# Expert rows gathered from two tables of 4 KB rows, u two slots ahead of v, instead of one table of 8 KB rows

## What was changed

The two expert tables stay apart in memory. A slot is now filled by two indirect DMAs of 128 rows of 4 KB, u into the first half of the buffer, v into the second. GpSimd issues u of slot s, then v of slot s - 2. The u half waits for the dot of the slot that held it (`dot_ready`), the v half for its matmuls (`v_used`). The dot waits for u alone (`u_in`), the matmuls for v (`v_in`). The special case of the last slot, with its index arithmetic on VectorE, goes.

```diff
+U_LEAD = 2
...
-        def wait_free(eng, at):
+        def wait_free(eng, at, rows_used=None):
             before = at - RING
             if before < 0:
                 return
             if before >= NCH:
-                eng.wait_ge(v_used, before - NCH + 1)
+                eng.wait_ge(rows_used, before - NCH + 1)
             else:
                 eng.wait_ge(pe_used if STREAM[before][2] == "pe" else dve_used, _use_count(before))
...
-            for s in range(SLOTS):
-                at = NCH + s
+            for s in range(SLOTS + U_LEAD):
                 if s == SLOTS // 2:
                     pool.wait_ge(gcol_ready, 1)
                     g.tensor_tensor(gcol_diag[:, :, :], ...)
-                if s % 8 == 0:
-                    pool.wait_ge(idx_ready, s // 8 + 1)
-                wait_free(pool, at)
-                if s == SLOTS - 1:
-                    break
-                g.indirect_dma_start(out=ring[at % RING][:, :], out_offset=None, in_=a["experts"],
-                                     in_offset=bass.IndirectOffsetOnAxis(ap=idx[:, s:s + 1], axis=0),
-                                     ).then_inc(rows_in[s % RING], 16)
-
-            halves = a["experts"].rearrange("e (t d) -> (e t) d", t=2)
-            pool.wait_ge(idx_last_ready, 2)
-            for n, rows_of in enumerate((rows_in[s % RING], v_last_in)):
-                g.indirect_dma_start(out=ring[at % RING][:, n * D:(n + 1) * D], out_offset=None, in_=halves,
-                                     in_offset=bass.IndirectOffsetOnAxis(ap=idx_last[n][:, :], axis=0),
-                                     ).then_inc(rows_of, 16)
+                if s < SLOTS:
+                    if s % 8 == 0:
+                        pool.wait_ge(idx_ready, s // 8 + 1)
+                    wait_free(pool, NCH + s, dot_ready)
+                    g.indirect_dma_start(out=ring[(NCH + s) % RING][:, 0:D], out_offset=None, in_=a["expert_u"],
+                                         in_offset=bass.IndirectOffsetOnAxis(ap=idx[:, s:s + 1], axis=0),
+                                         ).then_inc(u_in[s % RING], 16)
+                r = s - U_LEAD
+                if r >= 0:
+                    wait_free(pool, NCH + r, v_used)
+                    g.indirect_dma_start(out=ring[(NCH + r) % RING][:, D:2 * D], out_offset=None, in_=a["expert_v"],
+                                         in_offset=bass.IndirectOffsetOnAxis(ap=idx[:, r:r + 1], axis=0),
+                                         ).then_inc(v_in[r % RING], 16)
...
             def expert_dot(s):
-                dve.wait_ge(rows_in[s % RING], 16 * (s // RING + 1))
+                dve.wait_ge(u_in[s % RING], 16 * (s // RING + 1))
...
             for s in range(SLOTS):
                 pe.wait_ge(diag_ready, s + 1)
-                if s == SLOTS - 1:
-                    pe.wait_ge(v_last_in, 16)
+                pe.wait_ge(v_in[s % RING], 16 * (s // RING + 1))
...
-        "experts": np.concatenate([peer_u[0], peer_v[0]], axis=1),
+        "expert_u": peer_u[0],
+        "expert_v": peer_v[0],
```

More of the change, by code:

```diff
@@ L292, in build @@
         x_mid_tok = y_tok
-        idx_last = [sb(f"idx_last{n}", [P, 1], U32) for n in range(2)]
         gcol_row = sb("gcol_row", [P, D // 2])
@@ L338, in build @@
         ring_in = [sem(f"ring_in{b}") for b in range(RING)]
-        rows_in = [sem(f"rows_in{b}") for b in range(RING)]
+        u_in = [sem(f"u_in{b}") for b in range(RING)]
+        v_in = [sem(f"v_in{b}") for b in range(RING)]
         pe_used, dve_used, v_used = sem("pe_used"), sem("dve_used"), sem("v_used")
@@ L378, in build @@
         logits_ready, gate_exp, idx_ready = sem("logits_ready"), sem("gate_exp"), sem("idx_ready")
-        idx_last_ready, v_last_in = sem("idx_last_ready"), sem("v_last_in")
         dot_ready, gelu_ready, diag_ready = sem("dot_ready"), sem("gelu_ready"), sem("diag_ready")
@@ L932, in _ @@
                     gate_norm(hg)
[L933 to L938, removed]
                 expert_dot(s)
```

## What the kernel has to compute

```python
def peer_ffn(h, peer_wq, peer_keys, peer_u, peer_v):
    ...
        s_top, i_top = lax.top_k(s, PEER_TOPK)
        cand = s_top[..., 0, :, None] + s_top[..., 1, None, :]
        ...
        best, pos = lax.top_k(cand.reshape(n_tok, PEER_HEADS, PEER_TOPK * PEER_TOPK), PEER_TOPK)
        experts = jnp.take_along_axis(...)
        g = jax.nn.softmax(best, axis=-1).astype(xc.dtype)
        u = peer_u[experts]
        v = peer_v[experts]
        a = jax.nn.gelu(jnp.einsum('thkd,td->thk', u, xc), approximate=False) * g
        return jnp.einsum('thk,thkd->td', a, v)
```

## Baseline

| | |
|---|---|
| time, median of 3 runs | 398.3 us (398.01 to 401.53) |
| the profiled execution: its own time | 400.4 us |
| its span on the slowest core (core 6) | 398.7 us (all cores: 393.7 to 398.7) |
| busy: PE, DVE, POOL, ACT | 251.7, 223.7, 99.5, 71.0 us |
| DMA | 127.08 MB, mean 319 GB/s; the queue of the gathers 67.11 MB |
| chain of waits: DMA, PE, DVE | 52%, 22%, 18% |

### One profiled run, no edit

One profiled execution on the slowest core, in us unless ns is written; L12 is line 12 of the kernel. 1 busy time (PEld: TensorE's weight loads), 2 busy tenths in 40 slices (PEclk: granted clock), 3 DMA queues, 4 the chain that ended last, 5 costly groups with the idle time before them and its releaser, 6 DMA issues.

```text
span 398.7 us, 4462 instructions; the slowest of 8 cores (393.7 to 398.7 us)
## 1 busy us (share of the span) xinstructions
PE 251.7 (63%) x1691; PEld 134.3 (34%) x1691; DVE 223.7 (56%) x544; ACT 71.0 (18%) x178; POOL 99.5 (25%) x88
## 2 busy tenths in 40 slices
PE   3987789569899760696054572645635565656844
PEld 1665577246668760584011110101001000101600
DVE  0334235855637629294699548964489454444454
ACT  3421233022401020023122001200012000000102
POOL 0000004940010000028221632265422544433000
PEclk9998899689899895799565855676555855555776
DMA  7999999999979999999999999999999999999991
GB/s 222 313 329 322 341 332 328 339 328 310 321 219 321 336 346 337 339 339 331 335 306 334 335 343 339 341 334 337 338 330 339 321 339 335 335 332 339 333 309 45
DMA packets 18745, 127.08 MB, mean 319 GB/s; under 512 B 2338, under 2 KB 2850, under 8 KB 4260
## 3 DMA queue, kind: packets, MB, share of 16 engines
q0 software_dynamic: 9360, 67.11, 50.0%
q1 hardware_dynamic: 8784, 59.25, 45.1%
q10 hardware_dynamic: 580, 0.44, 0.4%
HBM read 126.53 MB, written 0.26 MB: 318 GB/s over the span
## 4 chain that ended last, share of the span: by engine, by line
DMA 52%; PE 22%; DVE 18%; issue 5%; POOL 1%; ACT 1%; SPq 1%; DVEq 0%; POOLq 0%
DMA ring<-in_experts,idx 33%; DMA ring<-in_ada_rows 7%; DMA ring<-in_ada_mix 7%; PE ps L1240 5%; PE ps L1060 4%; DMA ring<-in_w_out 4%; DVE ring L710 4%; PE ps L1008 3%; PE ps L962 2%; PE ps L1137 2%; DVE ring L911 1%; POOL ring L477 1%; PE ps L1150 1%; PE ps L1142 1%; PE ps L990 1%
## 5 line engine op out<-in xcount | busy, mean ns | idle before, releaser
L1240 PE MATMUL ps<-ring,diag 128*64 128x512 f32 x256 | 106.0, 946 | 95.9 <-DVE diag L919 95.9
L911 DVE SCALAR_TENSOR_TENSOR ring<-ring,hf_tok 128x1024 f32<-128x1024 f32 x64 | 78.4, 1226 | 68.4 <-DMA ring<-in_experts,idx 68.3
L477 POOL DMA_INDIRECT ring<-in_experts,idx x63 | 73.0, 1158 | 170.2 <-PE ps L1240 97.0
L1240 PEld LDWEIGHTS ps<-ring,diag 128*64 128x64 f32 x256 | 19.6, 189 | 179.0 <-DVE diag L919 173.8
L710 DVE SCALAR_TENSOR_TENSOR ring<-ring,silu_row 128x1024 f32<-128x1024 f32 x32 | 39.9, 1290 | 16.7 <-DMA ring<-in_ada_rows 16.7
L628 ACT ACTIVATE gel<-dot 128x1 f32<-128x1 f32 x64 | 13.0, 203 | 156.1 <-DVE ring L911 156.1
L919 DVE TENSOR_SCALAR diag<-fold,gel,gate 128x64 f32<-128x64 f32 x64 | 21.6, 337 | 1.4 <-ACT gel L628 1.4
L1060 PE MATMUL ps<-ring,hfd 128*64 128x128 f32 x256 | 16.1, 288 | 8.0 <-DVE hfd L846 8.0
L1008 PE MATMUL ps<-w_kva,x_t 128*128 128x192 f32 x96 | 18.5, 345 | 1.9 <-DVE w_kva L685 1.9
L1060 PE MATMUL ps<-ring,h_own 128*64 128x128 f32 x288 | 18.7, 289 | 0.0
L1008 PEld LDWEIGHTS ps<-w_kva,x_t 128*128 128x128 f32 x96 | 16.5, 201 | 4.7 <-issue 3.4
(11 more groups left out here) (213 smaller groups left out, 316.5 us busy)
## 6 DMA issues: line engine op xcount, KB each, us to landing
ring<-in_ada_rows SPq DMA_DIRECT2D x16, 1024.0 KB, 20.3
ring<-in_ada_mix SPq DMA_DIRECT2D x8, 1024.0 KB, 24.2
ring<-in_w_gate SPq DMA_DIRECT2D x8, 1024.0 KB, 27.0
ring<-in_wq SPq DMA_DIRECT2D x8, 1024.0 KB, 26.3
ring<-in_w_poolx SPq DMA_DIRECT2D x4, 1024.0 KB, 8.2
ring<-in_w_out SPq DMA_DIRECT2D x4, 1024.0 KB, 15.5
x_t<-in_x_t SPq DMA_DIRECT2D x4, 768.0 KB, 20.0
ring<-in_uq SPq DMA_DIRECT2D x2, 768.0 KB, 35.1
```

What stands on the lines that cost most here:

```text
L477: g.indirect_dma_start(out=ring[at % RING][:, :], out_offset=None, in_=a["experts"], in_offset=bass.IndirectOffsetOnAxis(ap=idx[:, s:s + 1 ...
L911: v.scalar_tensor_tensor(out=u, in0=u, scalar=1.0, in1=hf_tok[:, :], op0=ALU.mult, op1=ALU.mult, accum_out=dot[:, s:s + 1]).then_inc(dot_r ...
L1240: ins = mm(ps[half * OWN:(half + 1) * OWN, 2, :], diag[s % 4][:, :], rows[:, half * D // 2:(half + 1) * D // 2], start=(s == 0), stop=(s = ...
```

## On the chip

The edit cost 2.9% of the run time.

The changed kernel takes 411.5 us (median of 6 runs) where the kernel before takes 398.2: 1.0287 times as long, with a 95% interval of 1.0244 to 1.0331. The ratio compares only executions in the faster of two states that a program on all 8 cores shows, so it is not the quotient of the two medians. In the profiled executions the eight cores span 400.6 to 409.2 us (mean 404.8) where they spanned 393.7 to 398.7 (mean 396.2).

What follows compares the result with a forecast made beforehand. The prediction took the kernel to be bound, in the changed stage, by the transfers of the expert rows. It summed 398.3 + 5 (packets) - 1 (tail) to about 402 us, 8 times in 10 between 395.5 and 412.

Steps and rivals of the forecast that it cites:

- What bounds the stage: Gather stage: transfers of expert rows set the pace, 16 DMA engines busy 0.99 of 310 to 340 us at 333 GB/s.
- The term for the packets: Gather stage: twice as many packets, of 4 KB rows, cost 2.5% of about 200 us, plus 5 us.
- the slower stretch early in the kernel: From 10 to 30 us, 6 KB rows mixed with small loads reach 321 GB/s, against 341 for 8 KB rows.
- GpSimd stays off the path: Gather issue: 128 gathers instead of 65 take 2.6 us a slot against 3.1 us of transfer; counted as nothing.
- The tail: After the last v landing: weights are ready, only one slot's matmuls of 2.0 us remain, minus 1 us.
- The other side: Gather stage and end: 4 KB rows cost nothing, u halves free earlier, fuller queue, shorter tail; ends near 394 us.

## Looking back

### Why the prediction was right in its direction and too small

The prediction was about 402 us: 398.3 before, plus 5 for the smaller packets, minus 1 for a shorter tail. Measured were 411.5 us, 2.9% above the kernel before instead of 1%.

The main cause of the 2.9% is the row size. With the rows cut to 4 KB and little else changed (one table, old order, old waits) the kernel already took 407.2 us, a ratio of 1.0177 to the kernel before that was run beside it. The rest, about 1%, came with a tail in which the DMA engines no longer end together. The engines that move the expert rows are busy for 0.99 of the stage in both kernels, so what a packet takes is what the stage takes: 387.7 ns for 8 KB before, 199.4 ns for 4 KB after, 2.9% more for the same bytes. Summed up, the gathers take 205.3 us per engine where they took 199.0.

- **What bounds the stage** was said rightly: the transfers, at full DMA share and 324 GB/s where it was 334.
- **The term for the packets**, 5 us out of 2.5% of 200, was nearly right: 6.3 us. Its grounds were weak, since the slower stretch early in the kernel also holds small loads. A firmer reading is the packet's own duration, and the trace of the kernel before held it: the last slot and two chunks of weights came in rows of 4 KB, and most of their packets took 159 ns, where most packets of 8 KB took 309. Two of 159 are 2.9% more than 309, which of the gathers' 199 us is an estimate of 5.8. The Trainium skill, "DMA: Bandwidth & Descriptors", section "Why small descriptors are slow (HBM only)", gives a fixed cost of about 3 cycles a packet beside one cycle for every 32 bytes; an estimate by that is 262 cycles for two packets of 4 KB against 259 for one of 8 KB, 1.2%. The trace shows 2.9%, and the measurement decides.
- **GpSimd stays off the path**: so it did. It issued 128 gathers instead of 65, yet they landed 29 us after their issue (27 before), with the engines never short of work. The prediction had widened the upper side of its range, 395.5 to 412, for a GpSimd that refills the queue too slowly. That did not happen, so it is luck that 411.5 lies inside the range.
- **The tail** is the step that failed. The prediction let the last landing move with the rate alone and took 1 us off for the shorter work behind it; it counted nothing for engines that run out of work at different times. The work behind the last landing did shrink, from 3.0 to 1.2 us on the slowest core. But the last landing, on the slowest core of each execution, moved from 390.8 to 403.1 us, twice what the packets explain. The 16 engines no longer end together: the completions of one late transfer lie 16.4 us apart where they lay 4.3 apart, the last slot lands when the slowest engine is done, and the others stand idle. In the last 30 us of the gathers an engine of the mean core was idle for 6.7 us instead of 2.3. These 4.48 us (6.74 less 2.26) are the term that the sum had at nothing; with rows of 4 KB alone (one table, old order) the idle time was 2.2. The slowest core also moved away from the mean, by 1.9 us in the two profiled executions, but by about as much as single executions differ in this.
- **Why the engines drift** is shown in part. With two tables it needs neither the lead of u over v (without it the kernel took 413.5 us, the completions 13.6 us apart) nor the earlier release of the u half (with u held until the matmuls 411.2 us and 15.4). Two tables bring it by themselves: in the order of before (v issued right behind u, both held back by the matmuls), going from one table to two raised the ratio from 1.018 to 1.040 and the distance of the completions from 6.1 to 15.6 us. And one table does not prevent it: with v issued two slots behind u and u released at the dot it was still 13.0 us at a ratio of 1.026; which of these two did it was not tried apart. Among the variants with rows of 4 KB it stayed small only in the one where the two halves of an expert lie side by side in memory and are also fetched one right behind the other. That the memory serves such neighbours more evenly to the engines would fit; no run here looks into the memory, so it stays open.
- **The other side** that the prediction named, u freed earlier and a fuller queue, ending near 394 us, had nothing to win: the queue was full already, with the engines busy for 0.99 of the stage before the change.

### What to carry to other kernels

Where all 16 DMA engines are busy throughout, a gather of the same bytes in smaller rows costs time by packet: here two rows of 4 KB took 2.9% longer than one of 8 KB, so tables that are read with the same index belong side by side, and each index is fetched as one row. Look for packets of the new size in the trace of the old kernel before estimating what they cost. Read a DMA-bound stage twice: by the duration of a packet, and by how the engines' share fades at its end, because the last transfer lands with the slowest engine, and the kernel ends with the slowest core. Here, letting the buffers go earlier gained nothing while the queue was already some 27 us long: 411.5 us with u freed at the dot, 411.2 with u held until the matmuls.

### What was not expected of the hardware

Gathers of 64 rows of 8 KB into 64 partitions, two for each slot, mostly ran far below one of 128 rows into 128. With two such transfers for each slot the packets of 8 KB took 518 ns instead of 388, the stage moved 238 GB/s on the slowest core instead of 334, with the engines just as busy, and the kernel took 491.5 us. The Trainium skill, "SBUF — State Buffer", section "Door 1: The DMA port swizzle (why `[64,N]` ≈ `[32,N]`)", says that DMA bandwidth depends on how many of 16 ports the partitions reach, and by its table partitions 0 to 63 reach only the even ones. The slower packets would fit that, but which port a packet took is not in the trace, and it cannot be all: one core of the profiled execution went from 242 to 350 GB/s on the way with the same transfers, and in another execution one core was done after 401.6 us where the slowest took 492.4. What decides between the two paces stays open.

Also unexpected: the packet of 4 KB took the same 199 to 200 ns in all six orders and placements of the rows, while the distance between the engines went from 6 to 16 us. Here the mean rate of the engines and their balance changed independently of each other.
